# Expert layer of a two-block network: all up products first, down products of 384 tokens summed in PSUM, the last 128 tokens' experts taken row by row with indirect DMAs

### What does this kernel compute?

```python
N_KEYS = 128; N_EXPERTS = 128 * 128; PEER_HEADS = 8; PEER_TOPK = 16
def one_block(xb):                       # 128 tokens
    q = (xb @ w_query).reshape(tb, PEER_HEADS, 2, PEER_KEY_DIM // 2)
    s = jnp.einsum('thpd,hpnd->thpn', q, sub_keys).astype(jnp.float32)
    top_s, top_i = lax.top_k(s, PEER_TOPK)
    cand_s = top_s[:, :, 0, :, None] + top_s[:, :, 1, None, :]
    cand_i = top_i[:, :, 0, :, None] * N_KEYS + top_i[:, :, 1, None, :]
    best_s, pos = lax.top_k(cand_s, PEER_TOPK)            # of 256 a head
    eid = jnp.take_along_axis(cand_i, pos, axis=-1)       # 8 x 16 experts a token
    gate = jax.nn.softmax(best_s, axis=-1)
    act = gelu(einsum('thkd,td->thk', expert_down[eid], xb))
    return einsum('thk,thkd->td', gate * act, expert_up[eid])
```

### What does the change do?

* The number of tokens that go through the dense gates falls from 512 to 384 (`DT`): three tiles of 128. The fourth tile is still chosen on DVE, but not turned, and its picks stay as lists.
* All 128 ups are made for all 512 tokens before any down: 40 beside the choice, 12 in the dense loop (three passes of four), 4 in its tail and 72 in a new part (`LATE`). Their operand is a normalised copy of x (`up_hi`, `up_lo`), made during the query projection, so ACT applies gelu straight out of PSUM (`Ups.activate`) and the POOL scaling goes. The ups of the last nine groups are gated by DVE before they are stored; those of the first seven are stored ungated and gated after loading.
* All 128 downs have 384 columns and add up in the eight PSUM banks over all 16 groups. `x` is added once, at the end. The Strassen scheme is no longer used in the experts (it stays in the MLP of the second block).
* Downs are fed from two group buffers in turn; SP loads group g + 2 (ups of 384 tokens, and gates for the first seven groups) during group g.
* For the last 128 tokens: `Values.place_next` issues 128 DMAs on ACT's queue, DRAM to DRAM, which lay the down weights out again as one row of 4 KB for each expert (`values_by_expert`, 64 MB, runs of 512 bytes). When all have landed, POOL issues for each of the 128 picks one indirect DMA for the row of each token (128 rows of 4 KB into a ring of `ROWS = 7`) and one for the up product of each token (128 values of 4 bytes). DVE adds the rows up, weighted (`add_row`, 1024 columns each, 128 of them), spread over the down units 12 to 119. PE turns the sum and adds it to the banks ahead of the last group.
* Semaphores and buffers are reused under `continued` and `placed`; branches of `feed_forward` that only the experts used are removed.

```diff
 EARLY_GATES = 4
 MERGE_ORDER = [1, 2, 4, 5, 0, 3] + list(range(6, 3 * C))
 GT = 64
-GBLOCKS = T // GT
+DENSE = TT - 1
+DT = DENSE * P
+GBLOCKS = DT // GT
+UPS = EXPERT_GROUPS * C
 UP_TILE = C + 2
-UP_DENSE = 2 * C
+UP_DENSE = 4 * DENSE
 UP_TAIL = C // 2
-UP_FIRST = C // 2
-GROUPS_AHEAD = (TT * UP_TILE + UP_DENSE + UP_TAIL + UP_FIRST) // C
+LATE = UPS - TT * UP_TILE - UP_DENSE - UP_TAIL
+LATE_GROUPS = LATE // C
+RAW_GROUPS = EXPERT_GROUPS - LATE_GROUPS
+GROUPS_AHEAD = EXPERT_GROUPS
+LAST_GROUP = EXPERT_GROUPS - 1
+ROWS = 7
+ACT_PARTS = [0, 32, 64, PICKS]
+SLOT_UNITS = range(C + C // 2, LAST_GROUP * C)
...
+        values_dram = nc.dram_tensor("values_by_expert", [N_KEYS * N_KEYS, D], F32).ap()
+        class Values:
+
+            table = values_dram.rearrange("(a g j) (d n) -> g d a j n", g=EXPERT_GROUPS, j=C, n=P)
+            units = aps["u_experts"]
+            done = 0
+
+            @classmethod
+            def place_next(cls, act):
+
+                if cls.done == UPS:
+                    return
+                g, d = divmod(cls.done, C)
+                act.dma_start(cls.table[g, d], cls.units[UPS + cls.done].rearrange("a (j n) -> a j n", j=C)).then_inc(values_placed.sem, 16)
+                cls.done += 1
...
                 for k in range(LISTS - w.AHEAD):
                     w.hi_step(act, None, QUERY + RING + k, None)
+                    Values.place_next(act)
+                    if k < C:
+                        act.wait_ge(up_scaled.sem, up_scaled.at(k + 1))
+                        nc.scalar.activation(up_hi[:, k, :], up_raw[:, k, :], ACT.Copy).then_inc(up_hi_ready.sem, 1)
...
+                    if k < C:
+                        nc.vector.scalar_tensor_tensor(up_raw[:, k, :], x[:, k, :], gains[:, 1, k:k + 1], rstd[:, :],
+                                                       ALU.mult, ALU.mult).then_inc(up_scaled.sem, 1)
+                    if 0 < k <= C:
+                        dve.wait_ge(up_hi_ready.sem, up_hi_ready.at(k))
+                        nc.vector.tensor_tensor(up_lo[:, k - 1, :], up_raw[:, k - 1, :], up_hi[:, k - 1, :].bitcast(F32), ALU.subtract)
...
-                weights.multiply(pe, None, k, None, psum[:, self.bank + k % 2, :], (act_hi, act_lo)).then_inc(weights.unit_done.sem, 1)
-
-            def copy(self, act, loop, k, per):
+                weights.multiply(pe, None, k, None, psum[:, self.bank + k % 2, :], (up_hi, up_lo)).then_inc(weights.unit_done.sem, 1)
+
+            def activate(self, act, loop, k, per):
                 turn = (self.first + k) // 2
                 act.wait_ge(weights.unit_done.sem, weights.done(k) if loop is None else loop * per + weights.done(k))
                 act.wait_ge(ups_stored[k % 2].sem, 16 * (turn + 1) if loop is None else loop * (16 * per // 2) + 16 * (turn + 1))
-                nc.scalar.activation(self.buffer[:, k % 2, :], psum[:, self.bank + k % 2, :], ACT.Copy).then_inc(up_copied.sem, 1)
...
+                nc.vector.scalar_tensor_tensor(value_rows[:, :], picks[:, 0, :], float(N_KEYS), picks[:, 1, :], ALU.mult, ALU.add).then_inc(sparse_step.sem, 1)
+                nc.vector.scalar_tensor_tensor(places[:, 0, :], picks[:, 1, :], float(N_KEYS), picks[:, 0, :], ALU.mult, ALU.add).then_inc(sparse_step.sem, 1)
+                nc.vector.tensor_copy(sparse_gates[:, :], picks[:, 2, :]).then_inc(sparse_step.sem, 1)
+                dve.wait_ge(sparse_step.sem, sparse_step.at(3))
+                nc.vector.tensor_scalar(act_places[:, :], places[:, 0, :], float(T), token_places[:, 0:1], ALU.mult, ALU.add).then_inc(sparse_step.sem, 1)
+                dve.wait_ge(sparse_step.sem, sparse_step.at(4))
...
+        def slots_in(n):
+            if n not in SLOT_UNITS:
+                return []
+            k, units = n - SLOT_UNITS[0], len(SLOT_UNITS)
+            return list(range(PICKS * k // units, PICKS * (k + 1) // units))
+        def act_part(s):
...
+                    load_gates(RAW_GROUPS)
+                    load_gates(RAW_GROUPS + 1)
+                    load_group(0)
+                    for k in range(LATE):
+                        i, c = divmod(k, C)
+                        if c == 0 and i:
+                            load_gates(RAW_GROUPS + i + 1 if i + 1 < LATE_GROUPS else 0)
+                        load(k)
+                        sp.wait_ge(ups_gated.sem, ups_gated.at(k + 1))
+                        late.store(sp, None, k, None)
+                    for g in range(EXPERT_GROUPS):
+                        for d in range(C):
+                            load(LATE + g * C + d)
+                            if g == 0 and d == 0:
+                                load_gates(1)
+                                sp.wait_ge(w.unit_done.sem, w.done(LATE - 1))
+                                load_group(1)
+                            if d == 1 and g + 2 < EXPERT_GROUPS:
+                                sp.wait_ge(inner_lo_ready.sem, inner_lo_ready.at((g + 1) * C))
+                                if gated_later(g + 2):
+                                    load_gates(g + 2)
+                                load_group(g + 2)
+                    sp.wait_ge(w.unit_done.sem, w.done(LATE + UPS - 1))
+                    following.load(sp)
...
+                    def down(i, g, d, first=False, last=False):
+                        for c in range(C):
+                            if d == 0:
+                                pe.wait_ge(inner_lo_ready.sem, i * (2 * C) + inner_lo_ready.at(g * C + c + 1) if i is not None else inner_lo_ready.at(g * C + c + 1))
+                            mm = multiply(i, g, d, c, first, last)
+                        mm.then_inc(w.unit_done.sem, 1)
+                    def multiply(i, g, d, c, first, last):
+                        if i is not None:
+                            return w.multiply_chunk(pe, i, LATE + g * C + d, 2 * C, psum[:, d, 0:DT], inner[g % 2], c, first, last)
+                        return w.multiply_chunk(pe, 0, LATE + g * C + d, 0, psum[:, d, 0:DT], inner[g % 2], c, first, last)
+                    with pe.Fori(0, LATE_GROUPS) as i:
+                        for k in range(C):
+                            late.free_bank(pe, i, k, C)
+                            w.multiply(pe, i, k, C, psum[:, late.bank + k % 2, :], (up_hi, up_lo)).then_inc(w.unit_done.sem, 1)
+                    for d in range(C):
+                        if d == late.bank:
+                            pe.wait_ge(up_copied.sem, UPS + 2)
+                        down(None, 0, d, first=True)
+                    with pe.Fori(0, (EXPERT_GROUPS - 2) // 2) as i:
+                        for g in (1, 2):
+                            for d in range(C):
+                                down(i, g, d)
+                    pe.wait_ge(rows_read.sem, rows_read.at(PICKS))
+                    for c in range(C):
+                        nc.tensor.matmul(psum[:, c, DT:T], sparse_sum[:, c * P:(c + 1) * P], ident[:], start=False, stop=False)
+                    for d in range(C):
+                        down(None, LAST_GROUP, d, last=True)
+                    following.tensor(pe)
...
+                    for k in range(LATE):
+                        w.hi_step(act, None, k + w.AHEAD, None)
+                        Values.place_next(act)
+                        if k < 2:
+                            Values.place_next(act)
+                        for c in first_chunks(k):
+                            inner_hi_step(0, c)
+                        late.activate(act, None, k, None)
+                    for g in range(EXPERT_GROUPS):
                         for d in range(C):
+                            w.hi_step(act, None, LATE + g * C + d + w.AHEAD, None)
+                            if g < LAST_GROUP:
+                                inner_hi_step(g + 1, d)
+                            elif d:
+                                if d == 1:
+                                    act.wait_ge(rows_read.sem, rows_read.at(PICKS))
+                                following.scalar_chunk(act, d - 1)
...
+                    def add_row(s):
+                        part = act_part(s)
+                        if s in ACT_PARTS:
+                            picked = slice(ACT_PARTS[part], ACT_PARTS[part + 1])
+                            dve.wait_ge(acts_gathered[part].sem, 16 * (picked.stop - picked.start))
+                            nc.vector.tensor_tensor(factors[:, picked], sparse_acts[:, picked], sparse_gates[:, picked], ALU.mult).then_inc(factors_ready.sem, 1)
+                            dve.wait_ge(factors_ready.sem, factors_ready.at(part + 1))
+                        dve.wait_ge(row_loaded[s % ROWS].sem, row_loaded[s % ROWS].at(16 * (s // ROWS + 1)))
+                        if s == 0:
+                            nc.vector.tensor_scalar(sparse_sum[:, :], rows[:, 0, :], factors[:, 0:1], None, ALU.mult).then_inc(rows_read.sem, 1)
+                        else:
+                            dve.wait_ge(rows_read.sem, rows_read.at(s))
```

(51 more changed lines are left out.)

783 lines of the change are left out of this document (324 added, 459 removed).

### What does the profiler show before the change?

The page is one execution under the profiler, slowest core; times in us unless marked ns, Lnnn a source line. Parts: engine busy times, 40 slices in busy tenths (PEclk is TensorE's granted clock), DMA queues, the critical chain, the costliest instruction groups (busy, mean ns, idle before and its releaser), DMA issues. The chain is left out here.

```text
span 2918.3 us, 45983 instructions
## 1 busy us (share of the span) xinstructions
PE 2877.5 (99%) x17046; PEld 2337.1 (80%) x17046; DVE 1963.8 (67%) x3415; ACT 1167.7 (40%) x1721; POOL 375.3 (13%) x253
## 2 busy tenths in 40 slices
PE   9999999999999999999999999999999999999998
PEld 7656778877788888788888888777896888788887
DVE  4675379999655655577788776667545464577777
ACT  3356223346543343343444443524134352444344
POOL 0200045542333221000000000020320000000000
PEclk9999999999999999999999999999999999999999
DMA  4212324457756545244443344232002233223332
GB/s 146 89 44 65 109 94 130 135 200 293 288 201 216 191 161 187 80 130 129 127 132 115 98 132 142 88 95 70 10 3 94 91 119 116 72 73 101 100 96 79
DMA packets 107072, 353.15 MB, mean 121 GB/s; under 512 B 11681, under 2 KB 12705, under 8 KB 105410
## 3 DMA queue, kind: packets, MB, share of 16 engines
q1 hardware_dynamic: 106946, 351.42, 36.4%
HBM read 298.95 MB, written 52.43 MB: 120 GB/s over the span
## 5 line engine op out<-in xcount | busy, mean ns | idle before, releaser
L156 ACT ACTIVATE weights_hi<-weights_raw 128x1024 fp32r<-128x1024 f32 x426 | 445.8, 1052 | 494.6 <-PE psum L198 242.3
L198 PE MATMUL psum<-act_hi,weights_hi 128*128 128x512 f32 x1592 | 632.1, 397 | 4.9 <-PEq L1335 1.7
L198 PE MATMUL psum<-act_hi,weights_lo 128*128 128x512 f32 x1592 | 628.8, 395 | 0.0
L198 PE MATMUL psum<-act_lo,weights_hi 128*128 128x512 f32 x1592 | 628.8, 395 | 0.0
L164 DVE TENSOR_TENSOR weights_lo<-weights_raw,weights_hi 128x1024 fp32r<-128x1024 f32 x333 | 420.5, 1268 | 103.2 <-ACT weights_hi L156 102.9
L198 PEld LDWEIGHTS psum<-act_hi,weights_hi 128*128 128x128 f32 x1592 | 298.5, 187 | 81.2 <-issue 8.8
L198 PEld LDWEIGHTS psum<-act_hi,weights_lo 128*128 128x128 f32 x1592 | 298.4, 187 | 73.0
L198 PEld LDWEIGHTS psum<-act_lo,weights_hi 128*128 128x128 f32 x1592 | 298.5, 187 | 72.7 <-issue 1.2
L184 PE MATMUL psum<-inner_hi,weights_hi 128*128 128x512 f32 x688 | 271.8, 395 | 0.0
L184 PE MATMUL psum<-inner_lo,weights_hi 128*128 128x512 f32 x688 | 271.8, 395 | 0.0
L184 PE MATMUL psum<-inner_hi,weights_lo 128*128 128x512 f32 x688 | 271.8, 395 | 0.0
(11 more groups left out here) (507 smaller groups left out, 5883.0 us busy)
## 6 DMA issues: line engine op xcount, KB each, us to landing
weights_raw<-in_u_experts SPq DMA_DIRECT2D x256, 512.0 KB, 3.7
gates_dram<-gates_stage SPq DMA_DIRECT2D x8, 4096.0 KB, 12.2
gates_of_group<-gates_dram SPq DMA_DIRECT2D x16, 2048.0 KB, 11.6
weights_raw<-in_u_mlp SPq DMA_DIRECT2D x64, 512.0 KB, 3.6
ups_dram<-up_products SPq DMA_DIRECT2D x64, 256.0 KB, 2.2
up_group<-ups_dram SPq DMA_DIRECT2D x8, 2048.0 KB, 8.9
weights_raw<-in_u_in SPq DMA_DIRECT2D x24, 512.0 KB, 4.2
weights_raw<-in_u_merge SPq DMA_DIRECT2D x24, 512.0 KB, 3.6
```

Source lines behind the costliest of these rows:

```text
L156: self.nc.scalar.activation(self.hi[slot][:, :, :], self.raw[:, slot, :].rearrange("p (c n) -> p c n", c=C), ACT.Copy).then_inc(self.hi_re ...
L198: mm = self.nc.tensor.matmul(out, w[slot][:, c, :], a[:, j, 0:tokens], start=first and n == 1, stop=last and n == 3 * len(chunks))
```

### What were the times without the change?

| | us |
|---|---|
| median of 3 runs (lowest, highest) | 2921.73 (2920.3, 2923.72) |
| span of the profiled execution, first to last instruction | 2918.3 |
| PE busy | 2877.5 (99%) |
| DVE busy | 1963.8 (67%) |
| ACT busy | 1167.7 (40%) |
| POOL busy | 375.3 (13%) |

### What was predicted before the run?

PE, busy 99% of the span, was taken to set the time. Span 2918.3 - 154.3 - 16.9 + 0.8 - 0.3 + 8 + 8 = 2763.6 us; with 3.4 us around it, median 2767 us, range 2748 to 2880.

### Did it help?

Faster: a run takes 4.3% less time than it did.

The changed kernel takes 2795.8 us (median of 4, 2794.2 to 2798.4) against 2921.3 us (2920.3 to 2923.7): a ratio of 0.957, 95% interval 0.956 to 0.959. Forecast were 2767 us, range 2748 to 2880. The sign and the range held; 29 us of the forecast's gain did not come. In the profiled execution (2798.4 us) the span is 2796.5 us, so the span shrank by 121.8 us where the sum of the prediction had 154.7. Spans miss 33 us and medians 29 for two reasons: this execution is the slowest of its four, 2.5 us above their median, and what lies around the span is 1.9 us here (2798.4 - 2796.5), not the 3.4 that was added to the forecast.

The account below looks back on a forecast made before the run.

Parts of the forecast that it names:

- two small losses: In the downs: PE's wait for group 1 and DMA traffic, 8 us each, together anywhere from 0 to 45 us.
- downs, 384 columns: Experts' downs: 128 units at 4.2 us, 537.6 us instead of 691.9, saving 154.3 us, loss of Strassen included.
- dense, three passes: Dense loop: three passes instead of four, saving 16.9 us; the four ups move to the late part at their old price.
- choice: Choice of experts: seven small DVE instructions per 128 columns added, put at nothing, at most 1 us.
- gap at group 1: First downs: PE waits 4 to 12 us for group 1 to load and be gated; 8 us taken.
- rival (4): Experts' downs take 716.8 us, total 2946 us; half-price 256-column rows stand against it; hardly any chance.
- The price per DMA: POOL's indirect DMAs in the downs: 1.2 us each taken, hidden up to 1.33 us, above that 144 x price - 191.
- rival (1): Downs: POOL's descriptors moderately late, 1.5 to 2.3 us each; at 1.9, 83 us lost, total 2850; chance 0.14.
- Rival (3): Downs: POOL shut out while DVE runs, slower than before; 3.1 us a DMA gives 3020 us; chance 0.10, very late copy included.
- DMA traffic: Downs: weights, rows, groups and gates need 367 GB/s, tight for some 28 units; 0 to 56 us, 8 taken.
- Copy: Copy by expert, before the downs' rows: 2.5 us for each of 128 DMAs against room of 4.1; hidden.
- the sign named for it: Downs: DVE waiting for `value_row_ring` or `sparse_acts` would show the forecast wrong, through POOL or traffic.

Follow-up runs that it names:

- even spreading: Changed kernel with GpSimd's order altered: 40 activations gathered first, then one per row instead of two, in four parts instead of three; 2777.4 us.
- the kernel with seven: Changed kernel without gathers of rows 7 to 127 and of all activations; VectorE does its 128 additions on the seven rows read; 2765.5 us.
- last experiment: VectorE's four instructions for row and activation places moved behind the dense gates, on the 2764.2 us variant of the changed kernel; 2761.5 us.

### Why the prediction came out as it did

The measured 2795.8 us lie within the range, and at the very edge of what the forecast allowed its two small losses (0 to 45 us, up to 2796). The two places lost 43 us, but 24 of them in GpSimd's pace, to which the sum gave nothing. That the total still fell where it did is in part luck: the allowance was made for another cause, and the remaining six rows of the sum, of both signs, add up to 5.7 us only.

The sum of the prediction beside the two spans, in us:

```
term                              forecast   measured
downs, 384 columns                 -154.3     -159.5   691.9 - 532.4
dense, three passes                 -16.9      -14.6   157.2 - 120.2 - 22.4
sum's turns on PE, less a turn       +0.5       +1.8   16 matmuls; the turn is in the choice
choice                                0         +4.1   first dense matmul 624.8, was 620.7
gap at group 1                       +8        +18.9   16.1 idle, 2.8 at half clock
rest of the downs                    +8        +24.3   577.4 - 534.2 - 18.9; GpSimd's pace
ups of the tail and late part         0         -2.7   424.5 - (404.8 + 22.4)
behind the experts                    0         +5.9   1049.6 - 1043.7
sum                                -154.7     -121.8   2796.5 - 2918.3
```

*Downs.* Right. The cost per column holds at 384 too, so rival (4) is out. Strassen's scheme was worth less than the width that it stood in the way of: by the rows of before an estimated 28 us (42 units at 5.6 us are 235, as 7 x 3 x 7 x 12 products of 0.1175 they are 207), against 128 x 1.4 = 179 us for a quarter of the columns.

*GpSimd.* The step that failed, inside a total that held. The price per DMA was taken from the right side, 1.2 us, and it was right as a duration. The step from duration to pace was not made: between two of them GpSimd takes 0.3 us, so the pace is 1.46 to 1.5. The prediction had set the point at 1.33 and written down what lies beyond it; rival (1) came true just above that point, at 24 us and not 83. The even spreading gave back 18.4 of them. Rival (3) did not: with VectorE busy 65 to 77% of the time the DMAs' mean is 1.20 us, and 0.965 in the kernel with seven, which ran while VectorE had next to nothing to do. The longest of all is 2.5 us. The Trainium skill, "SBUF — State Buffer", section "SBUF: two separate sides", gives 620 ns for such a DMA alone and about 3100 ns beside a VectorE copy in a 2-port mode. This case's trace has neither figure: from 1225 to 1460 all of VectorE's instructions but one have two inputs.

*DMA traffic.* Mis-sized the other way. Of the 8 us taken, about 3 are seen (2.8 us of idle PE from 1225 to 1460 with even spreading). The bound of 56 was far off. But traffic also sits in the next term: 9 us of the gap at group 1 came from rows on the same engines.

*Gap at group 1.* Place and mechanism as forecast, size not: 16.1 us, over the end of its range (4 to 12). The landing was taken as 11 us, or 20 with the first seven rows on the same engines. They were, and group 1 took 22.4 us (1172.6 to 1195.0). The middle of the range was chosen though nothing in the order of issue kept the rows away. Besides, the range counts from the last issue as if that came with the first down; it came 3 us later (1172.6 against 1169.7):

```profile
1172.57 1.08 SPq L2221 DMA_DIRECT2D group<-ups_dram  x1
```

The fall of the clock after it, 2.8 us, had no term at all, and the second loss has 9.6 us of the same kind: here **an idle PE was charged twice**.

*Choice and dense.* Forecast 0, at most 1. The four instructions cost 1.1 (last experiment). Seen besides: VectorE's `place_one_hot` (L1385) runs 6.6 us in each of four tiles beside GpSimd's, 5.5 on average before; of this about as much comes back, as VectorE no longer waits for GpSimd (4.4 us before) and for the turned picks (1.5). 1.7 of the 4.1 us lie ahead of the choice: PE enters it at 381.6 us, where the kernel before did at 379.8. In the other kernels with the same choice the first up starts at 383.3 to 385.1 us and the first dense matmul at 623.0 to 624.8, in step, so these 1.7 us are not the change's to explain. The rest of the 2.3 us by which even 623.0 is late, 1.2 us, was not traced. The three passes took 2.3 us more than forecast: their granted clock is 0.98, which is 2.4 us in 120.2.

*Copy.* Hidden, as forecast: a piece of 512 bytes costs 31 ns of an engine (9.3% of 16 engines' 2796.5 us for 133120), 2.0 us a copy, where 2.5 was taken and 4.1 was the room. But only just: the last lands at 1170 us, as the first row is asked for. ScalarE's queue takes 541 ns to issue one, with 333 for a load on SyncE's, and up to 10.4 us once, without a trace on PE:

```profile
L263 ACTq DMA_DIRECT2D values_by_expert<-in_u_experts x128: 541/541/10385, 297.2 to 1164.5; - x128
```

*Ups of the tail and late part.* The -2.7 us are luck. The changed kernel ran them at 0.229 us a matmul, the kernel before at 0.233 (last section): for 76 units of 24 some 7 us, which no term has, less 3.7 us of new waits for ScalarE and for weights.

*VectorE.* Right: a row's addition takes 1280 ns (forecast 1277), `inner_lo` of 384 columns 554 (552).

*Behind the experts.* No term was there. 5.3 of the 5.9 us is the block's end, which hangs on the activations' gathers.

Of "what the changed profile would show", the pitch and the place of the gap came, and VectorE's load was lower (65 to 77%, not 80 to 90); "no gap from group 2 on" and "DMAs at or under 1.3 us" did not, and the sign named for it, VectorE waiting for `value_row_ring`, did.

### What carries over to other kernels?

A queue's price is the distance between the starts of its instructions, not their duration; where an engine feeds a ring, compare that pitch with the pace at which the ring is drained in its densest stretch, and spread small requests so that the densest stretch lies under it. Where a large load gates in-order engines, ask what else is issued into the same 12 us, and move that first: taking the wait alone away handed it to the next load. A forecast of many microseconds of idle PE should carry a term for the clock behind them; here it was 2.8 us for a gap of 16.1, and 9.6 for 14.2 us of short gaps.

### What did the runs show of the hardware?

- An indirect DMA of 128 rows of 4 KB and one of 128 numbers hold GpSimd equally long: 0.94 us at least, 1.20 on average beside a busy VectorE, and 0.3 us between two. GpSimd's timeline in the kernel with seven gathers, its only undisturbed ones, one every 1.24 us:

```profile
1172.17 0.94 POOL L2385 DMA_INDIRECT value_row_ring<-values_by_expert,value_rows  x1 [0.30 <-issue]
1173.42 0.94 POOL L2385 DMA_INDIRECT value_row_ring<-values_by_expert,value_rows  x1 [0.30 <-issue]
```

- With GpSimd gathers of single numbers in a block, PE's wait at its end is 8.7 to 10.7 us, without them 3.4 (seven rows) or 4.4 (128 rows). It is no longer with 176 than with 128, and no shorter where the last of them was issued over 400 us before.
- After 16.1 us of idle PE the granted clock is 0.50 for 5.6 us; after 14.1 us in the kernel with seven rows and 15.5 with even spreading for an estimated 3.4 and 4.0 us, by windows of granted clock 0.50 and then 0.77 and 0.78. Shorter gaps bring it down too, and not each of them: windows of the changed kernel with 2.5 and 1.5 us of idle PE.

```profile
1360.00:1380.00 20.00, 17.47 (x86) 17.47 (x87) 13.56 (x19) 5.89 (x8) 16.04 (x14) 0.83 0.84 287
1380.00:1400.00 20.00, 18.55 (x106) 17.91 (x105) 13.74 (x17) 5.90 (x8) 16.04 (x14) 1.00 0.68 216
```

- A matmul of 512 columns has two rates at a granted clock of 1.00. In the same 300 us of late ups, the changed kernel and then the one with seven rows and all activations:

```profile
800.00:1100.00 300.00, 300.00 (x1312) 246.14 (x1311) 97.82 (x110) 86.00 (x111) 0.00 (x0) 1.00 0.91 279
...
800.00:1100.00 300.00, 300.00 (x1288) 242.99 (x1287) 95.14 (x107) 83.28 (x108) 0.00 (x0) 1.00 0.90 272
```

  That is one every 0.229 us and one every 0.233, the rate of the kernel before and of the kernel without the copy (1288 as well, DMA share 0.55). The code of the loop and the DMA share are alike in the two shown; what decides stays open. Over the late ups it is 5 us, and it limits what a single pair of kernels can tell.
